# Two retention weight chunks split during the last attention heads, one projection moved ahead, and the routing and the last expert block reordered

## The diff under test

1. Chunks 0 and 1 of the second stage's weights are split in heads 6 and 7 of the last attention tile, on ACT behind the copy of the turned probabilities, on DVE behind the work on the memory keys; the second stage splits chunks 2 to 7. Tiles that were in the way (`kn`, `msq`, `b_x`) get other addresses.
2. PE projects tile 1's retention queries and keys ahead of tile 0's turn, not inside it.
3. Routing: PE works out the ranks of tile 6 behind the logits of tile 7; DVE places tile 6 and then tile 7 behind the selection of tile 7, and scales the last tile's rows (`hn`) after that.
4. The first gather reads its row numbers from the table itself, not from a copy.
5. Last expert block: ACT splits down chunk 0, stores the block before, copies the turned hidden rows, and splits down chunk 1; DVE follows this order.

```diff
@@ -241,8 +241,8 @@
         assert nc.sbuf_base == B["base"] + top + 16 * KB
         mTh, mTl = at_("m_mth", [P, MT, KD * P], 32 * KB, F32R), at_("m_mtl", [P, MT, KD * P], 40 * KB, F32R)
         mT, mb = at_("m_mt", [P, MT, KD * P], 40 * KB), at_("m_x", [P, D], top + 4 * KB)
-        km, kn = at_("m_k", [P, MT, CW], 94 * KB), at_("m_kn", [P, MT, CW], top + 8 * KB)
-        msq, ang = at_("m_sq", [P, CW], top + 10 * KB), at_("m_ang", [P, NT, HD // 2], top)
+        km = at_("m_k", [P, MT, CW], 94 * KB)
+        ang = at_("m_ang", [P, NT, HD // 2], top)
         turns, rest = at_("m_turns", [P, NT, HD // 2], top + KB), at_("m_rest", [P, 2, NT, HD // 2], top + 2 * KB)
         m_ = lambda name, shape, dt=F32: sbuf(nc, st, "m_" + name, shape, dt)
         mgk, mhalf4 = m_("gk", [P, 1]), m_("mhalf", [P, CH])
@@ -253,6 +253,9 @@
         bias, ext, rev = t_("bias", [P, AH, 2 * P]), t_("ext", [AH, EXT]), t_("rev", [AH, REL])
         qH, qL = t_("qh", [P, AH, P], F32R), t_("ql", [P, AH, P], F32R)
         qk, qkn, sq = t_("qk", [P, 2, AW]), t_("qkn", [P, 2, AH, 2, HD]), t_("sq", [P, 2, AW])
+        past_sq = nc.sbuf_base - 2 * AW * 4
+        kn, msq = nc.alloc_sbuf_tensor_at("m_kn", [P, MT, CW], F32, offset=past_sq), nc.alloc_sbuf_tensor_at(
+            "m_sq", [P, CW], F32, offset=past_sq + MT * CW * 4)
         junk = t_("junk", [P, D], BF16)
         place_p = nc.sbuf_base
         Pr, PTs = t_("p", [P, 2, WIN * P]), t_("pt", [P, 2, WIN * P])
@@ -596,6 +599,8 @@
                         mem_turned(1)
                     if t == LAST and h in (3, 5):
                         mem_take((3, 5).index(h))
+                    if t == LAST and h >= AH - SPLIT_AHEAD:
+                        B["W"].split_hi(act, h - (AH - SPLIT_AHEAD))
             act.wait_ge(angles, 1)
             act.activation(B["sin"][:], rest[:, 0], ACT.Sin)
             act.activation(B["cos"][:], rest[:, 1], ACT.Sin)
@@ -922,6 +927,8 @@
                     if t == LAST and h == 7:
                         mem_sums(1)
                         mem_norm(1)
+                    if t == LAST and h >= AH - SPLIT_AHEAD:
+                        B["W"].split_lo(dve, h - (AH - SPLIT_AHEAD))
             dve.sem_inc(angles, 1)
             finish(NT - 1)
             for m in range(MT):
@@ -939,6 +946,9 @@
 assert NT == KD
 
 
+SPLIT_AHEAD = 2
+
+
 def w_out_row(raw, k):
 
     per = KD * DE // D
@@ -956,8 +966,9 @@
         xT, x_in, xt_in, ssx_done, xt_hi, xt_lo = (B[n] for n in ("xt", "x_in", "xt_in", "ssx_done", "xt_hi", "xt_lo"))
         load_turned, load_rows = B["load_turned"], B["load_rows"]
         t_ = lambda name, shape, dt=F32: sbuf(nc, st, "b_" + name, shape, dt)
+        xb = t_("x", [P, D])
         sbuf(nc, st, "b_high", [P, KD, BCW])
-        xb, ident = t_("x", [P, D]), t_("ident", [P, P])
+        ident = t_("ident", [P, P])
         B["x"] = xb
         xTh, xTl = t_("xth", [P, 2, KD * P], F32R), t_("xtl", [P, 2, KD * P], F32R)
         junk = t_("junk", [P, D], BF16)
@@ -1154,7 +1165,7 @@
                 i.then_inc(pj.hi, 1)
 
             turned(0)
-            for k in range(KD):
+            for k in range(SPLIT_AHEAD, KD):
                 W.split_hi(act, k)
             sum_squares(0)
             turned(1)
@@ -1210,6 +1221,7 @@
                     if k == KD - 1:
                         mm.then_inc(pj.full, 1)
             pe.wait_ge(const_in, CONSTS)
+            project(1, QK)
             pe.wait_ge(state0, 1)
             for t in range(NT):
 
@@ -1218,7 +1230,7 @@
                 for j in range(4):
                     mm = pe.transpose(TR[:, j * P:(j + 1) * P], qkr[:, j * P:(j + 1) * P], ident[:])
                 mm.then_inc(tr.full, 1)
-                if t + 1 < NT:
+                if 0 < t < NT - 1:
                     project(t + 1, QK)
 
                 pe.wait_ge(qcn_done, t + 1)
@@ -1619,11 +1631,12 @@
                 if t + 1 < NT:
                     w_out(t + 1, 0)
                 turn_h(t)
-                if t:
+                if t and t + 1 < NT:
                     ranks(t - 1)
                 if t + 1 < NT:
                     w_out(t + 1, 1)
                 logits(t)
+            ranks(NT - 2)
             ranks(NT - 1)
 
         @block.vector
@@ -1716,6 +1729,12 @@
                 own(dve.tensor_tensor(pair[:, t, 1, 1:2].bitcast(F32), pair[:, t, 0, 1:2].bitcast(F32), ev[:, one], ALU.mult))
                 dve.sem_inc(dest_done, 1)
 
+            def normed(t):
+                dve.wait_ge(r_done, t + 1)
+                if t >= B:
+                    dve.wait_ge(hn_out[t % B], loads(t - B))
+                dve.scalar_tensor_tensor(hn[:, t % B, :], h[:, t % B, :], r[:, t:t + 1], gf[:], ALU.mult, ALU.mult).then_inc(hn_done, 1)
+
             for t in range(NT):
                 residual(t, 1)
                 if t:
@@ -1723,17 +1742,16 @@
                     select(t - 1)
                 if t + B < NT:
                     mixed(t + B)
-                dve.wait_ge(r_done, t + 1)
-                if t >= B:
-                    dve.wait_ge(hn_out[t % B], loads(t - B))
-                dve.scalar_tensor_tensor(hn[:, t % B, :], h[:, t % B, :], r[:, t:t + 1], gf[:], ALU.mult, ALU.mult).then_inc(hn_done, 1)
                 if t + 1 < NT:
+                    normed(t)
                     residual(t + 1, 0)
-                if t:
-                    place(t - 1)
+                    if t:
+                        place(t - 1)
             logit(NT - 1)
             select(NT - 1)
+            place(NT - 2)
             place(NT - 1)
+            normed(NT - 1)
             own(dve.tensor_copy(counts[:], RK[:, NE:2 * NE]))
 
             own(dve.memset(one_n[:], 1.0))
@@ -1887,11 +1905,14 @@
 
             def gather(i):
 
-                if not is_first(i):
-
-                    wait_apart(pool, xt_done, i, pool_passed)
+                if is_first(i):
+                    rows_of_0 = bass.IndirectOffsetOnAxis(ap=ids[:, 0, 0:1].bitcast(U32), axis=0)
+                    pool.indirect_dma_start(out=xg[:], out_offset=None, in_=d["hn"], in_offset=rows_of_0,
+                                            bounds_check=SEQ - 1, oob_is_err=False).then_inc(xg_in, 16)
+                    return
+                wait_apart(pool, xt_done, i, pool_passed)
                 pool.tensor_copy(ix[:], ids[:, bass.ds(place(i), 1), 0]).then_inc(ix_set, 1)
-                wait_apart(pool, ix_set, i + 1, pool_passed)
+                wait_apart(pool, ix_set, i, pool_passed)
                 pool.indirect_dma_start(out=xg[:], out_offset=None, in_=d["hn"],
                                         in_offset=bass.IndirectOffsetOnAxis(ap=ix[:], axis=0),
                                         bounds_check=SEQ - 1, oob_is_err=False).then_inc(xg_in, 16)
@@ -1963,14 +1984,15 @@
                     split(i + 1, GU[2])
                     turn_x(i + 1)
                     split(i + 1, GU[3])
-                if p is not None:
+                if p is not None and more:
                     store(p)
 
             turn_x(0)
             last = turns(act, turn)
-            for j in DN:
-                split(last, j)
+            split(last, DN[0])
+            store(last - 1)
             turn_h(last)
+            split(last, DN[1])
             store(last)
 
         @block.tensor
@@ -2113,7 +2135,8 @@
     B["xt"] = sbuf(nc, st, "b_xt", [P, 2, KD * P])
     assert nc.sbuf_base == base + 104 * 1024
     B["a_g"], B["m_g"], b_g = (sbuf(nc, st, f"{name}_w_g", [P, KD]) for name in "amb")
-    B["W"] = Weights(c, "b", rows(d["w_in"], KD)[:, :, BC0:COLS], d["mix_norm_g"], BCW, b_g, low, nc.sbuf_base)
+    B["x_at"] = nc.sbuf_base
+    B["W"] = Weights(c, "b", rows(d["w_in"], KD)[:, :, BC0:COLS], d["mix_norm_g"], BCW, b_g, low, nc.sbuf_base + 4 * D)
     x_in, xt_in, ssx_done = c.sem("b_x_in"), [c.sem(f"b_xt_in{i}") for i in range(2)], c.sem("b_ssx_done")
     xt_hi, xt_lo = c.sem("b_xt_hi"), c.sem("b_xt_lo")
 
```

## The computation

```python
xn = rms_norm(h, mix_norm_g)
proj = xn @ w_in                      # qa ka va | qb kb vb gb | qc
out_a = chunked_relpos_attention(qah, kah, va, rel_bias)      # 8 heads
ret   = head_group_norm(chunkwise_retention(rotary(qb), rotary(kb) * 64 ** -0.5, vb), ret_gn_g)
out_b = silu(gb) * ret                                        # 4 heads
out_c = memory_cross_attention(qc, mem_n, w_mem_kv, qn_c, kn_c)   # 4 heads, 256 memory rows
h  = h + concatenate([out_a, out_b, out_c]) @ w_out
hn = rms_norm(h, ffn_norm_g)
...
g_sel = argmax(softmax(hn @ w_router_group + b_router_group))     # one group of four
top_p, top_i = top_k(softmax(e_logits of that group), 2)          # two of its eight experts
...
y = (silu(xb @ w_gate[e]) * (xb @ w_up[e])) @ w_down[e]           # per expert
out = h + sum over a row's two experts of weight * y
```

## The kernel as it stood

| what | value |
|---|---|
| time, median of 3 runs | 1334.05 us (1333.05 to 1336.55) |
| the profiled execution | 1336.66 us, span 1334.9 us |
| PE busy | 1187.3 us, 89% |
| DVE busy | 873.8 us, 65% |
| ACT busy | 719.9 us, 54% |
| POOL busy | 357.1 us, 27% |
| attention ends, second stage begins | 314.3 us from the span's start |
| third stage begins | 540.4 us |
| first expert product begins | 706.65 us |

### Profiler output for the unedited kernel

How to read it: one execution, slowest core, us unless ns; L and a number is a source line. 1 busy time by engine, 2 the same in 40 slices (tenths; PEclk the granted TensorE clock), 3 DMA queues, 4 the chain that set the end, 5 groups by cost and what they waited for, 6 DMA issues and landing times.

```text
span 1334.9 us, 18104 instructions
## 1 busy us (share of the span) xinstructions
PE 1187.3 (89%) x6152; PEld 1000.1 (75%) x6152; DVE 873.8 (65%) x1088; ACT 719.9 (54%) x840; POOL 357.1 (27%) x374
## 2 busy tenths in 40 slices
PE   5799999987899996699918999999999999999993
PEld 4688888876778885588816888877778777877772
DVE  5456555665354443455575988888888787888871
ACT  5355554555333331322226777777777777777751
POOL 0422211101342431111121432233323332333220
PEclk9999999998899996799958999999999999999996
DMA  7211110342122110456335999999999999999961
GB/s 280 70 41 41 40 41 27 130 184 79 63 80 71 56 49 24 152 205 228 136 112 195 388 375 368 367 355 359 358 369 354 350 364 359 351 363 364 366 242 16
DMA packets 60945, 279.32 MB, mean 209 GB/s; under 512 B 15184, under 2 KB 16992, under 8 KB 36320
## 3 DMA queue, kind: packets, MB, share of 16 engines
q1 hardware_dynamic: 51168, 261.85, 52.1%
q0 software_dynamic: 9728, 16.82, 5.1%
HBM read 265.75 MB, written 29.65 MB: 221 GB/s over the span
## 4 chain that ended last, share of the span: by engine, by line
DMA 25%; PE 18%; DVE 8%; issue 5%; ACT 3%; POOL 0%; SPq 0%; DVEq 0%; POOLq 0%; ACTq 0%
DMA weights_raw<-w_gate_dram 23%; PE pair L98 5%; PE pair L99 5%; PE pair L100 5%; DVE expert_l L1821 4%; DVE e_xtl L2037 3%; ACT e_xth L1936 2%; PE pair L1560 1%; PE bank L1595 1%; DMA e_xg<-hn_dram,e_ix 1%; PE pair L1982 1%; ACT expert_h L1817 0%; DMA e_ident<-ident_dram 0%; POOL row_dram L1493 0%; PE bank L1989 0%
## 5 line engine op out<-in xcount | busy, mean ns | idle before, releaser
L1821 DVE TENSOR_TENSOR expert_l<-weights_raw,expert_h 128x2048 fp32r<-128x2048 f32 x192 | 429.1, 2285 | 24.9 <-ACT expert_h L1817 24.7
L1817 ACT ACTIVATE expert_h<-weights_raw 128x2048 fp32r<-128x2048 f32 x192 | 365.7, 1914 | 128.6 <-DMA weights_raw<-w_gate_dram 75.7
L98 PE MATMUL pair<-expert_h,e_xth 128*128 128x512 f32 x512 | 207.1, 404 | 25.7 <-DVE e_xtl L2037 25.7
L99 PE MATMUL pair<-expert_l,e_xth 128*128 128x512 f32 x512 | 202.0, 395 | 0.0
L100 PE MATMUL pair<-expert_h,e_xtl 128*128 128x512 f32 x512 | 201.4, 393 | 0.0
L98 PEld LDWEIGHTS pair<-expert_h,e_xth 128*128 128x128 f32 x512 | 97.4, 190 | 54.6 <-issue 30.0
L1912 POOL DMA_INDIRECT out_dram<-e_y,e_ix_y x32 | 97.0, 3030 | 143.9 <-ACT e_y L1946 142.9
L100 PEld LDWEIGHTS pair<-expert_h,e_xtl 128*128 128x128 f32 x512 | 96.9, 189 | 22.0
L99 PEld LDWEIGHTS pair<-expert_l,e_xth 128*128 128x128 f32 x512 | 97.2, 190 | 18.3
L98 PE MATMUL pair<-expert_h,e_hth 128*128 128x512 f32 x256 | 103.5, 404 | 7.7 <-DVE e_htl L2041 7.7
L99 PE MATMUL pair<-expert_l,e_hth 128*128 128x512 f32 x256 | 101.2, 395 | 0.0
(11 more groups left out here) (293 smaller groups left out, 2404.9 us busy)
## 6 DMA issues: line engine op xcount, KB each, us to landing
weights_raw<-w_gate_dram SPq DMA_DIRECT2D x64, 1024.0 KB, 12.6
weights_raw<-w_up_dram SPq DMA_DIRECT2D x64, 1024.0 KB, 12.8
weights_raw<-w_down_dram SPq DMA_DIRECT2D x64, 1024.0 KB, 13.0
a_raw<-w_in_dram SPq DMA_DIRECT2D x8, 768.0 KB, 10.1
b_raw<-w_in_dram SPq DMA_DIRECT2D x8, 640.0 KB, 13.0
a_xt<-x_turned_dram SPq DMA_DIRECT2D x8, 512.0 KB, 3.3
a_x<-x_dram SPq DMA_DIRECT2D x8, 512.0 KB, 4.2
b_xt<-x_turned_dram SPq DMA_DIRECT2D x8, 512.0 KB, 3.3
```

The lines of the kernel that those rows point to most:

```text
L98: pe.matmul(out, ah, bh, start=first, stop=False, skip_group_check=True)
L99: pe.matmul(out, ah, bl, start=False, stop=False, skip_group_check=True)
L1817: act.activation(self.part(self.h, j), self.part(self.raw, j), ACT.Copy).then_inc(self.hi[j], 1)
L1821: eng.tensor_tensor(self.part(self.l, j), self.part(self.raw, j), self.part(self.h, j).bitcast(F32), ALU.subtract).then_inc(self.lo[j], 1)
```

## A guess before measuring

The prediction took PE to wait for something different in each of four stretches, so gains add: 3 us (attention and retention, net) + 7 (routing) + 6 (end) = 16 us, giving 1318 us, range 1311 to 1325.

## Measured

Run time went down by 0.94%.

The kernel after the change took 1324.14 us (median of 6 executions, 1319.31 us the fastest) against 1335.36 us before: a ratio of 0.9906, 95% interval [0.9878, 0.9934]. That is 11 to 13 us, against 16 us forecast.

The account below looks back on a forecast made before the run.

Parts of the forecast that it names:

- three stretches: Of four stretches forecast to add up: attention's end, retention, routing, end; in each PE waits for something else.
- the last expert block: End: chunk 0 split under the product before it, PE starts near 1306.2 and not 1311.86; 6 us saved.
- The attention's end: Heads 6 and 7: DVE waits for ACT's high part; second stage starts 3.5 us late, PE about 2 us late.
- The projection ahead of tile 0's turn: Retention: projection fills PE's 5.8 us idle at full clock; some 5 us saved, 3 us net with attention's end.
- the routing's 7 us: Before the experts: tile placed 3 us sooner, copy gone, gather 2 us shorter; first expert product 7.5 us sooner.
- That gains before the expert stage last: Expert stage: PE's use of the buffers releases the next loads, so nearly all of the 7.5 us should last.
- strongest case for slower: DVE's attention wait costs 3.5 us, load-limited expert stage returns the rest, end gains nothing: 1338 us; slower had chance 0.02.

Follow-up runs that it names:

- the routing and gather alone: Kernel before with only parts 3 and 4 (routing's new order, gather from the table): 1335.22 us against 1337.36, ratio 0.9981.
- rows scaled where before: Whole change, but DVE scales the last tile's rows behind the selection of tile 6, as before: 1321.05 us against 1337.46, ratio 0.9872.
- loads held: Whole change, but the second expert block's four gate and up loads wait until the first gather has landed: 1317.68 us against 1337.46, ratio 0.9862.
- the second measurement: The whole change measured again with no edit, against the kernel before: 1325.75 us against 1337.36, ratio 0.9916.

## Looking back

### Why the prediction was right in three stretches and wrong in the routing

**The main cause of the outcome is the last expert block.** Of 10.4 us between the two compared spans, 7.6 lie behind the last turned hidden rows; with the new order of the last block alone the kernel took 1331.03 us against 1337.36, 6.3 us less. 6 us were forecast. The mechanism was the forecast one: the first down chunk is split while PE is busy with the block before, and PE idles 1.93 us and not 7.65. A part is the clock. Before, the 12 products behind the long idle time came about 0.43 us apart, the lower level of 1.2 GHz; with the whole change they came 0.23 us apart, and the granted clock from 1300 to 1311 us was 1.00, the upper level of 2.4 GHz. With the last block's order alone the clock fell in the middle of them and the stretch from the last turned hidden rows to the store's copy took 9.96 us, not 9.03. Of the five kernels with the new order three took 9.92 to 9.96 us there and two 9.03, so about 1 us of the gain is not sure.

**The attention's end was forecast right.** The forecast was that DVE's wait for ACT's high part delays the second stage by 3.5 us, and that PE, no longer behind the first splits, makes up 1.5 of them, so that it starts 2 us late. Counted from DVE's first memory keys, the stage began 3.46 us later and PE in it 1.8 us later, and tile 0's projection ended 2.27 us sooner counted from the stage's begin: 1.2 us of loss. (The forecast had the clock at its lower level in both; from PE's first product to the copy of tile 0's queries and keys it averaged 0.83 before and 0.87 after.) With all chunks split in the second stage again the kernel took 1326.56 us against 1325.75, no difference that can be measured. So the early split of two chunks shows no gain: a split that is early, but on engines that at that moment stand in the way of the stage's end, pays with one hand what it gets with the other.

**The projection ahead of tile 0's turn was forecast at 5 us and gave 4.4.** From the copy of tile 0's queries and keys to tile 1's turn 26.41 us passed and not 30.76; with the early split undone 26.34. PE fills its wait for the rotation, and its granted clock over that stretch (336.6 to 344.9) is 1.00, where before it averaged 0.77 and then 0.74. The two together are 3.1 us at the third stage's begin; 3 were forecast.

**The step that failed is the routing's 7 us; the whole change got 0.8, the routing and gather alone 0.4 in the first expert product.** The forecast had four parts: the last tile placed 3 us sooner; the copy of the row numbers gone; so the gather starts near 686 us, 6 us sooner; and, ahead of the loads, it shrinks by 2 us. Counted from the third stage's begin:

| event, us | before | whole change | rows scaled where before | loads held |
|---|---|---|---|---|
| last scatter starts | 143.31 | 142.76 | 140.86 | 142.00 |
| table back | 148.63 | 149.36 | 146.90 | 148.36 |
| gather starts | 151.66 | 150.37 | 147.90 | 149.37 |
| gather's length | 10.19 | 10.69 | 8.09 | 4.65 |
| of it, GpSimd's instruction | 2.20 | 3.19 | 1.31 | 1.23 |
| of it, from there to its landing | 7.99 | 7.50 | 6.78 | 3.42 |
| first expert product | 166.23 | 165.45 | 160.38 | 158.42 |

1. The last tile was placed 1.6 us sooner, not 3 (its first scatter came 140.44 us behind the stage's begin and not 142.06): what had been a wait of 2.01 us for the ranks now holds the placing of tile 6.
2. The forecast didn't see what the scaling of the last rows would meet in its new place. That 1.28 us operation of DVE began 0.11 us before the scatter, which then took 2.01 us and not 0.96, and its 512 KB store was issued 1.1 us ahead of the last scatter, whose landing took 3.91 us and not 2.60. The table was back 0.7 us later than before, not sooner. The store explains less than half of the longer landing, since without it beside it the landing still took 3.41 us, and in the kernel with the last block alone, whose routing is that of before, it took 3.24 us. So 0.6 us are spread between kernels with the same routing, and the rest stays open. With the scaling put where it had been, in a gap in which DVE waits anyway, the scatter took 0.96 us, the table was back 2.5 us sooner, and the kernel took 1321.05 us.
3. Leaving the copy out saved 2 us between the table's return and the gather. But most of the copy's 1.87 us had been a wait behind an operation of DVE (the shortest copies take 0.18 us), and without the copy the gather's own instruction waited behind DVE instead: 3.19 us on GpSimd, where it had been 2.20.
4. The gather didn't shrink. The weight loads were issued 0.06 us behind its start, for they were hardly sooner than before (150.43 us behind the stage's begin in the whole change, 150.73 before), and the DMA engines were 0.87 busy until it had landed, at 325 GB/s. With the four loads held back they were 0.21 busy, the gather took 4.65 us, the first expert product came 7.0 us sooner than in the whole change, and the time fell to 1317.68 us. Of the 7.0 us, 4.1 are the loads' (7.50 us behind GpSimd's instruction became 3.42). 1.0 is the gather's earlier start, settled before a load was issued in either kernel. 2.0 are GpSimd's instruction; it took 1.31 us in the kernel with the rows scaled where before, beside the loads, so its length hangs on where the gather falls among DVE's operations and not on the loads. The loads are the largest part of what was missing: what ran beside the gather, more than its start, set when it landed.

**That gains before the expert stage last was right.** From the first expert product to the last turned rows the stage took 596.93 us before, 596.58 with the whole change, 596.50 with the loads held and 596.78 with the rows scaled earlier, though the first product came at quite different times; the other three kernels took 595.2 to 596.7 us. A shift of the begin goes through. That PE's use of the buffers releases the loads fits this; no run tests that cause alone.

The forecast's strongest case for slower was that DVE's wait costs 3.5 us, the expert stage gives the rest back and the end gains nothing. Only the late begin of the second stage came true: nothing was given back in the expert stage, and the end gained.

**That the time lies in the forecast range is in part luck.** The range was 1311 to 1325 us. 1324.14 us lies 0.9 us inside it and the second measurement, 1325.75 us, 0.75 outside. The routing gave 6.2 us less than forecast; the end, with its clock at the upper level, gave 1.6 more, and the spread of the first stage took 1.4 us.

### What to carry to other kernels

Before a transfer on the critical path is made to start sooner, look at what is issued beside it: here the same gather, counted from the end of GpSimd's instruction, landed in 3.42 us alone and in 6.78 to 8.20 us beside four loads that nobody yet waited for. The kernel with one wait in front of them was 6.5 to 8.1 us faster, of which its trace gives the loads 4.1. Work moved "behind" a critical operation is not off the path when it shares an engine or a queue with what comes next, or when another engine's instruction waits for it, as the scatter did for DVE's scaling; put it into a gap in which its engine waits already. And a split or copy made earlier is a gain only if the engine that makes it is idle there and nothing that ends the stage queues behind it.

### What the runs showed of the hardware

An indirect transfer that GpSimd issues while DVE runs an operation with two inputs in SBUF waits for that operation. The timeline of DVE in the whole change:

```profile
679.04 1.28 DVE L1736 SCALAR_TENSOR_TENSOR o_hn<-o_h,o_r,o_gf 128x1024 f32<-128x1024 f32 x1 [0.23 <-DVE o_pair L1729]
...
686.82 8.90 DVE L1839 TENSOR_TENSOR expert_l<-weights_raw,expert_h 128x2048 fp32r<-128x2048 f32 x4
```

The timeline of POOL in it:

```profile
679.15 2.01 POOL L1505 DMA_INDIRECT row_dram<-o_pair,o_dest  x1 [0.54 <-DVEq L1730]
...
689.08 3.19 POOL L1910 DMA_INDIRECT e_xg<-hn_dram,row_ids  x1 [6.66 <-issue]
```

The timelines of DVE and, below it, of POOL with the loads held:

```profile
683.17 8.90 DVE L1840 TENSOR_TENSOR expert_l<-weights_raw,expert_h 128x2048 fp32r<-128x2048 f32 x4
```

```profile
685.18 1.23 POOL L1912 DMA_INDIRECT e_xg<-hn_dram,row_ids  x1 [6.41 <-issue]
```

The median gather takes GpSimd 1.06 us. DVE's splits follow one another without a pause; a seam is where one ends and the next begins. The first of these two gathers began just behind a seam (686.82 plus a quarter of 8.90 is 689.05) and ended at 692.27, about 1 us behind the next one (691.27). The second began 0.2 us before a seam (683.17 plus 2.23 is 685.40) and ended at 686.41, 1 us behind it. The scatter ended 0.84 us behind the scaling's end (680.32). A start 0.2 us sooner or later relative to DVE's seam can so be worth 2 us; in the kernel with the loads held this was luck. The scatters of the experts' outputs show the same: of 32 in the whole change 22 began 0.24 to 0.28 us behind the start of a split and took 3.48 to 3.52 us, and the 8 that began while no split ran took 1.57 to 1.62 us.

A split that begins behind the gather doesn't lengthen it. A later gather of the whole change, on POOL, and DVE's splits beside it:

```profile
754.39 1.06 POOL L1916 DMA_INDIRECT e_xg<-hn_dram,e_ix  x1 [0.88 <-POOL e_ix L1914]
755.46 1.52 POOL L1930 CAST e_ix_y<-row_ids 128x1 uint32 x1
```

```profile
754.66 4.48 DVE L1839 TENSOR_TENSOR expert_l<-weights_raw,expert_h 128x2048 fp32r<-128x2048 f32 x2
```

The gather kept its 1.06 us though the split began 0.27 us behind it, and the copy after it, which takes 0.2 us in 26 of the 32 blocks, took 1.52. A DVE operation with one input in PSUM held nothing up: the gather at 703.01 us ran beside the low part of the turned rows (702.88, 1.23 us) and took 1.03 us.

The Trainium skill says on its page "SBUF — State Buffer", section "Who interferes with whom", that a DVE instruction with two inputs in SBUF contends with a GpSimd instruction that reads SBUF, and in the section "Summary: rules for kernel authors" that of the two the second one to issue fully blocks until the first finishes. These traces agree where GpSimd came second, with 3.19, 2.01 and 1.23 us. Where DVE came second, as at 754.66, its split wasn't lengthened (two took 4.48 us, four elsewhere 8.90). The first of these sections also infers that such an operation doesn't hold up the writing of descriptors, the small records that tell the DMA engines what to move. The gather at 754.39 fits that. What waits would then be the reading of the row numbers from SBUF at the instruction's start; the runs don't measure the two parts one by one.

The gather's length beside loads was 8.09 to 11.26 us in six kernels, against 4.65 us without them; without GpSimd's instruction these are 6.78 to 8.20 us against 3.42. The page "DMA: Bandwidth & Descriptors" of the Trainium skill says in its section "Queues, rings and completion order" that each DMA engine takes turns between its queues, a packet at a time; how the shares fall between a gather and a load was not tried here.
